# Hybrid decoder step on eight cores: a third PSUM bank for the key/value products, gate matmuls moved inside products, eight warm-up matmuls

## The diff under test

- k and v products of the first six chunks go round three banks, `product1`, `product0` and `sample`; the last four products keep two. `bank_free` says which read a product waits for; the sample output waits for the read of v product 5, the last one in `sample` (k and v products are numbered 0 to 7).
- Gate jobs 6, 7, 8 and 9 join `LATE_JOBS`: one half step later, behind nine matmuls of its product, where they stood in front of it.
- The warm-up matmuls at the start are eight, where there were six.

```diff
--- before.py
+++ after.py
@@ -102,7 +102,7 @@
 FEED += [("x", 1 + OWN + _j, None, 32 if _j == 0 else 31 + 4 * _j) for _j in range(OWN)]
 FEED += [("o", e, None, 58 + e // 2 if e < 8 else 54 + e) for e in range(N_OUT)]
 RING = 6
-WARM = 6
+WARM = 8
 FEED_AT = {(k, a, b): i for i, (k, a, b, _) in enumerate(FEED)}
 CUT = [i for i, f in enumerate(FEED) if f[0] != "t"]
 FIRST_W = FEED_AT["w", 0, 0]
@@ -117,6 +117,9 @@
     return FEED_AT[kind, a, b]
 
 
+KV_BANKS = (1, 0, 2) * 4 + (1, 0, 1, 0)
+
+
 def low_at(i):
 
     return FEED[i][3] + (FEED[i][:2] == ("x", 3))
@@ -155,7 +158,7 @@
 GATES_AT = (32, 33, 34, 35, 40, 41, 43, 44, 50, 51, 52, 53)
 CUT_AT = tuple(conv_at if n >= H else gates_at - 1 for n, (conv_at, gates_at) in enumerate(zip(CONV_AT, GATES_AT)))
 
-LATE_JOBS = (4, 5, 10, 11)
+LATE_JOBS = (4, 5, 6, 7, 8, 9, 10, 11)
 SEG_MAX = 384
 XW = 3 + SEQ + 3 + DS
 
@@ -414,7 +417,12 @@
         def sample_ready(name):
             return multiplied_count(feed_index("w", U[name], 3))
 
+        def kv_place(name):
+            return 2 * name[1] + (name[0] == "v")
+
         def bank_of(name):
+            if name[0] in ("k", "v"):
+                return (pj[0], pj[1], smp)[KV_BANKS[kv_place(name)]]
             return pj[RES_AT[name] % 2]
 
         def result_read(name):
@@ -423,6 +431,17 @@
                 return S_[READ_BY[name]], 1
             kind, i = name
             return S_[{"xb": "tok_set", "k": "k_dec_set", "v": "v_set"}[kind]], i + 1
+
+        def bank_free(name):
+
+            if name[0] in ("k", "v"):
+                m = kv_place(name)
+                if m == 2:
+                    return S_["k_s_set"], 1
+                if m > 2:
+                    before = max(n for n in range(m) if KV_BANKS[n] == KV_BANKS[m])
+                    return result_read(("kv"[before % 2], before // 2))
+            return result_read(RESULTS[RES_AT[name] - 2][0])
 
         def turn_read(name):
             return S_["turn_free"], TURN_AT[name] + 1
@@ -548,7 +567,7 @@
                     u, chunk, n = U[name], OWN, None
                 if half == 0:
                     if RES_AT[name] >= 2:
-                        pe.wait_ge(*result_read(RESULTS[RES_AT[name] - 2][0]))
+                        pe.wait_ge(*bank_free(name))
                     if chunk != OWN:
                         wait_cut(feed_index("x", n))
                 if first_use:
@@ -774,6 +793,7 @@
                     if hs == N_HS - 4:
 
                         pe.wait_ge(S_["mix_s_set"], 1)
+                        pe.wait_ge(*result_read(("v", 5)))
                         pe.wait_ge(*turn_read("oA_s"))
                         pe.wait_ge(S_["v_s_set"], 1)
                     out_sample((2 * (hs - N_HS + 4), 2 * (hs - N_HS + 4) + 1))
```

## The computation

```python
h = _rmsnorm(x, norm_g)
proj = jnp.einsum('btd,de->bte', h, w_in)
qa, ka, va, ga, xb, gb, qc, kc, vc, gc = jnp.split(proj, SPLIT_IDX, axis=-1)
...
k_dec = kc * jnp.exp((C - 1 - idx)[:, None] * log_g[None, :])[None, None, :, :, None]
kv = jnp.einsum('bnjhd,bnjhe->bnhde', k_dec, vc)
...
r = jax.nn.sigmoid(jnp.einsum('btnd,nde->btne', xg, w_r.astype(f32)).reshape(B, T, W) + b_r.astype(f32))
i = jax.nn.sigmoid(jnp.einsum('btnd,nde->btne', xg, w_i.astype(f32)).reshape(B, T, W) + b_i.astype(f32))
log_a = -LRU_C * r * jax.nn.softplus(-lam.astype(f32))
a = jnp.exp(log_a)
mult = jnp.where((pos == 0)[None, :, None], 1.0, jnp.sqrt(-jnp.expm1(2.0 * log_a)))
u = mult * i * conv
_, h = lax.associative_scan(_lin_combine, (a, u), axis=1)
...
y = x + jnp.einsum('bte,ed->btd', mixed, w_out)
```

## Baseline

| | us |
|---|---|
| median of 3 runs | 274.85 |
| lowest, highest | 274.69, 275.56 |
| the profiled execution, its own time | 274.93 |
| its span on the slowest core (core 7) | 273.1 |
| spans of the 8 cores | 270.7 to 273.1 |
| TensorE matmul busy | 260.6 (95%) |
| VectorE busy | 187.0 (68%) |
| ScalarE busy | 160.2 (59%) |

### One profiled run, no edit

The page is one execution under the profiler, slowest core; times in us unless marked ns, Lnnn a source line. Parts: engine busy times, 40 slices in busy tenths (PEclk is TensorE's granted clock), DMA queues, the critical chain, the costliest instruction groups (busy, mean ns, idle before and its releaser), DMA issues.

```text
span 273.1 us, 4816 instructions; the slowest of 8 cores (270.7 to 273.1 us)
## 1 busy us (share of the span) xinstructions
PE 260.6 (95%) x1846; PEld 207.8 (76%) x1846; DVE 187.0 (68%) x357; ACT 160.2 (59%) x279; POOL 33.8 (12%) x74
## 2 busy tenths in 40 slices
PE   7589999699999999999999999999999999999996
PEld 5367668488887877877788987878888878767975
DVE  2464884698369965888454459998499935895452
ACT  4558997756693225976548684375807375385400
POOL 1003277301112000000300102010000000000100
PEclk9999999999999999999999999999999999999999
DMA  6999999787568800898991020202011201169212
GB/s 153 285 329 316 316 292 308 227 281 221 195 221 240 305 3 24 263 257 281 290 289 47 2 77 0 77 2 77 38 36 44 78 0 35 47 166 300 94 49 88
DMA packets 13991, 43.38 MB, mean 159 GB/s; under 512 B 1936, under 2 KB 3232, under 8 KB 13968
## 3 DMA queue, kind: packets, MB, share of 16 engines
q1 hardware_dynamic: 12048, 39.76, 46.4%
q0 software_dynamic: 768, 2.37, 3.3%
q10 hardware_dynamic: 1152, 0.94, 1.0%
HBM read 41.47 MB, written 1.84 MB: 159 GB/s over the span
## 4 chain that ended last, share of the span: by engine, by line
PE 56%; DVE 16%; DMA 10%; ACT 10%; issue 4%; POOL 2%; SPq 1%; ACTq 0%; DVEq 0%
PE product L491 12%; PE product L493 12%; PE product L492 12%; DMA raw<-in_w_units 10%; DVE jobs_cv L1218 4%; PE gate L491 2%; PE sample L517 2%; PE sample L791 2%; PE gate L493 2%; PE turn L568 2%; PE gate L492 2%; DVE ring_lo L1137 2%; PE state L517 1%; DVE jobs_tt L1263 1%; PE state L651 1%
## 5 line engine op out<-in xcount | busy, mean ns | idle before, releaser
L491 PE MATMUL product<-w,ring_hi 128*128 128x512 f32 x168 | 67.9, 404 | 1.3 <-issue 0.6
L492 PE MATMUL product<-w,ring_hi 128*128 128x512 f32 x168 | 66.0, 393 | 0.0
L493 PE MATMUL product<-w,ring_lo 128*128 128x512 f32 x168 | 65.9, 392 | 0.0
L1143 DVE SCALAR_TENSOR_TENSOR w<-raw,ng,w 128x512 fp32r<-128x512 f32 x72 | 49.7, 748 | 22.2 <-ACT w L881 22.0
L881 ACT ACTIVATE w<-raw,ng 128x512 fp32r<-128x512 f32 x72 | 46.6, 715 | 13.5 <-DMA raw<-in_w_units 10.5
L491 PEld LDWEIGHTS product<-w,ring_hi 128*128 128x128 f32 x168 | 31.6, 188 | 10.1 <-issue 3.1
L493 PEld LDWEIGHTS product<-w,ring_lo 128*128 128x128 f32 x168 | 31.6, 188 | 7.2
L492 PEld LDWEIGHTS product<-w,ring_hi 128*128 128x128 f32 x168 | 31.6, 188 | 5.8
L491 PE MATMUL product<-w,own_hi 128*128 128x512 f32 x64 | 26.4, 413 | 0.3 <-DVE w L1143 0.3
L493 PE MATMUL product<-w,own_lo 128*128 128x512 f32 x64 | 25.2, 394 | 0.0
L492 PE MATMUL product<-w,own_hi 128*128 128x512 f32 x64 | 25.2, 393 | 0.0
(11 more groups left out here) (324 smaller groups left out, 457.0 us busy)
## 6 DMA issues: line engine op xcount, KB each, us to landing
raw<-in_w_units SPq DMA_DIRECT2D x35, 512.0 KB, 7.6
raw<-in_x_T SPq DMA_DIRECT2D x14, 512.0 KB, 6.8
raw<-in_w_out SPq DMA_DIRECT2D x12, 512.0 KB, 3.6
raw<-in_x_rows SPq DMA_DIRECT2D x5, 512.0 KB, 9.0
first_x<-in_x_T SPq DMA_DIRECT2D x4, 256.0 KB, 7.5
first_rows<-in_x_rows SPq DMA_DIRECT2D x2, 512.0 KB, 14.6
raw<-in_w_units SPq DMA_DIRECT2D x2, 256.0 KB, 4.0
next_rows<-in_x_rows SPq DMA_DIRECT2D x1, 512.0 KB, 8.0
```

The source lines that it names most:

```text
L491: pe.matmul(out, a_hi, b_hi, start=first, stop=False)
L492: pe.matmul(out, a_hi, b_lo, start=False, stop=False)
L493: return pe.matmul(out, a_lo, b_hi, start=False, stop=last)
L1143: ins = dve.scalar_tensor_tensor(out=w_part(a, 1)[:, k, :], in0=src[:, kk * GW:(kk + 1) * GW], scalar=ng[:, k:k + 1], in1=w_part(a, 0)[:, ...
```

## Measured

Change in run time: +1.1%.

| | before | after |
|---|---|---|
| first comparison, us | median 274.95 (274.69 to 275.56, 4 runs) | 278.00 and 278.31 |
| ratio, 95% interval | | 1.0114 (1.0083 to 1.0144) |
| repeated comparison, means, us | 275.9 (21 runs, 274.7 to 276.9) | 277.9 (12 runs, 276.4 to 279.1) |
| ratio, 95% interval | | 1.0071 (1.0048 to 1.0094) |
| span of the slowest core, profiled, us | 273.1 (core 7) | 276.5 (core 4) |

Runs in which cores of a die had a mean granted clock of 0.9 or less are left out everywhere: two of the four of the changed kernel in the first comparison, and single ones later. The change makes the kernel slower: by 3.1 us there, by 2.0 us where more runs stand behind it.

What follows compares the result with a forecast made beforehand. TensorE was taken to set the end through the key/value stage, VectorE and ScalarE having little slack. Warm-up 0 us and late gates +1.5 us, containing +0.5 and -0.32 us, gave 276.3 us, range 274.6 to 277.1.

Steps and rivals of the forecast that it cites:

- The chain of delay: Key/value stage: gate job 7, 2.1 us later, delays root, scan and VectorE's queue; TensorE loses +1.5 us at gate job 11.
- The small stop ahead of it: Key/value stage: value rows behind the root and low parts behind the scan reach TensorE up to 0.5 us late; within +1.5.
- The third bank: Key/value stage: it takes away TensorE's wait for k_dec, -0.32 us, contained in the +1.5 us.
- The warm-up: Kernel start: two more matmuls add at most 1.5 us, but the next product matmul waits until 8.26 us anyway; cost 0 us.
- everything ahead of the key/value stage was put at nothing: Ahead of the key/value stage: the only term was the warm-up, at 0 us.

## Looking back

### Why the prediction was right in its mechanism and too small in its time

The prediction was 276.3 us, 1.5 us above the kernel before, with a range up to 277.1 us; 278.0 and 278.3 us were measured in the first comparison, +3.1 us. Slower was right, the time was outside the range.

**The main cause.** The gates of recurrence jobs 6 and 7 now stand behind nine product matmuls instead of in front of them. Job 7 is the last of its segment, and ScalarE's square root and VectorE's scan wait for it. This makes 1.7 us: from the first v read to the end the cores take 128.6 us in the mean instead of 126.9 us. The changed kernel with six warm-up matmuls took 128.6 us there and 278.1 us in all; with jobs 6 and 7 put back in front and nothing else changed, it took 126.8 us and 275.9 us, against 276.0 us for the kernel before. Jobs 6 and 7 were only moved together; that the delay runs through job 7 is read from the waits behind it. The +2.0 us of the repeated comparison (1.0071, 1.0048 to 1.0094) are this and 0.3 us that its interval does not tell from nothing.

**The chain of delay: right, with one stop left out.** The prediction said that ScalarE's wait for gate job 7, VectorE's wait for the root and everything VectorE had queued would move by 2.1 us. Measured at four instructions of that chain, laid over each other at the first v read: 2.1 us at each. It said that gate job 11, which needs ScalarE's read of job 10, is where this reaches TensorE, and gave +1.5 us there; it was 1.59 us late. The small stop ahead of it, up to 0.5 us, was there too, 0.51 us at the state matmuls, caused by the value read behind the root. What it did not name is that gate job 10 stops in the same way for ScalarE's read of job 9: TensorE was already 1.38 us late there, 0.96 us after the vanished wait for `k_dec`, and 1.59 us at job 11. The end of the sum is the same, since the last of these stops sets it. The whole stage came to 1.66 us. The last 0.1 us fits the restart of TensorE: behind the stop at job 11 the second gate matmul starts 0.20 us after the first, and 0.12 us after it in the kernel before, which had no stop there. That was not tried by itself.

**The third bank: right as a term, and worth little.** The prediction took off the 0.3 us that TensorE waited for VectorE's read of a k product (`k_dec`) ahead of gate job 11, and that wait went away. In the changed kernel the bank does more than that: late gates with two banks take 129.0 us in that stretch, 0.4 us more than with three. But with three banks, jobs 8 and 9 late and jobs 6 and 7 in front, the stretch is only 0.1 us shorter than before, 126.8 against 126.9 us. Three banks alone were not run.

**The warm-up: 0 us, not refuted.** The prediction allowed 1.5 us for the two added matmuls and let it end in a wait. In the mean of the eight cores six of them took 4.9 us and eight 6.0 us, 1.1 us more; single cores scatter as widely (4.3 to 5.5 us and 5.3 to 6.7 us), and on the two slowest cores they took 4.43 and 6.57 us. On the slowest core of the changed kernel the product matmul behind them found its data there and started at 8.55 us, where the slowest core of the kernel before had waited 1.51 us until 8.26 us. In the time nothing of it was seen: alone in the kernel before they gave 1.0019 (0.9996 to 1.0043), and the cores whose clock did not fall (mean granted clock 0.998 or more) took 272.1 against 272.0 us; in the changed kernel they took 273.8 us with eight and with six. A cost of up to 0.4% of the whole is not excluded by the interval.

**The step that failed: everything ahead of the key/value stage was put at nothing.** The prediction added its +1.5 us to 274.85 us, the median of three runs within 0.9 us, and put the upper end of its range 0.8 us above the sum; 28 runs of the same kernel later lay from 274.5 to 277.3 us. The time is that of the slowest of eight cores, and each core's early part depends on two things. One is when a small load (8 KB, `st_T`) lands near 48 us, on which VectorE waited 0 to 3.1 us in the profiles of the changed kernel and 0 to 2.5 us in that of the kernel before. The other is whether TensorE's clock falls to its lower level for a while, which costs 1.6 us. In the first comparison three cores of the changed kernel had such a fall right behind that wait, and they were its three slowest. Its slowest core stood level with the slowest core of the kernel before at 50.3 us and was 1.58 us behind it at the first v read, with the fall in between. So of the +3.1 us first measured, 1.7 us are the gates, and most of the other 1.4 us is this scatter: 1.1 us of it did not come again in the repeated comparison. The +2.0 us found there would have lain in the range, which reached 2.3 us above 274.85 us; the 277.9 us would not, since the kernel before itself took 275.9 us. The change does not make the falls more frequent: 55 of 168 cores before, 27 of 96 after. They come at other places too, near 13, 20 and 36 us in the profiles.

With that load issued first, the wait was gone on all eight cores, no clock fell in the profile, and the changed kernel took 275.3 instead of 277.9 us. The cores whose clock did not fall took 272.2 instead of 273.8 us, so about 1.6 of the 2.6 us come without any fall; that the rest comes from fewer falls (9 of 96 cores instead of 27 of 96) is argued from these counts and not shown by itself.

### What to carry to other kernels

Before work is put later in the order of a full engine, follow its result through the other engines to where it comes back: here nine matmuls of delay (2.1 us) on the gates that end a segment returned as 1.7 us, while the same move of the next two jobs, made together with the third bank, cost nothing. A buffer added against one wait is worth what the next wait leaves, and that was 0.1 us. Before a wait is blamed on a change, look for it in the kernel before. Where the time is the slowest of several cores, look at every core's early waits before trusting three runs: a load of 8 KB at the end of a queue was worth more (2.6 us) than the whole change.

### What the runs showed of the hardware

- An 8 KB load issued by GpSimd behind four others (896 KB) landed 9.8 to 11.7 us after its issue on the eight cores of one profile, and 6.1 to 7.9 us when issued first. The Trainium skill ("DMA: Bandwidth & Descriptors", section "Anatomy of one DMA — SWDGE (gpsimd) path") fits one DMA of this path as about 2.0 us plus its bytes over 436 KB per us, an estimate of 2.0 us for 8 KB. The traces do not agree under this load: DMA share was 0.76 to 1.02 in the stretches around 48 us on core 4, and the shortest landing seen was 6.1 us.
- TensorE's clock fell to 0.50 at 51.6 us on a core that had been busy 1.87 of the 3.60 us before, with no single idle time over 1.4 us in the profile. Three other cores of the same run waited 1.6, 1.4 and 1.0 us at the same place and kept 1.00. The idle time alone does not decide it, and what else does was not looked into.
- A stop of TensorE costs more than the idle time that the profile puts in brackets: 0.73 us by the starts of matmuls where 0.58 us stood in brackets, and 0.52 us where 0.36 us stood. The brackets count from the end of a row, 0.39 us long here, while the next matmul of an unbroken chain starts after 0.23 us.
